# Score tiles between the first head pair's projections, norms two steps a place, a third weight transfer ahead in the mixing, and the sums of A moved into the mixing

## The edit

1. *First pair.* Tiles 0 and 1 are projected as before, but two `bg_step`s now go with each place. Then `bg_flush(2)`, and the projections of tiles 2 and 3 become fillers of `attend`, between the first 16 score tiles of unit 0 (query tile 0 of both heads; query tile 1 of the first head). Phase 0 leaves those 16 of its 80 tiles out. The scores and `pv` of unit 0 wait for the q, k and v of their own query tile instead of those of the last.
2. *First weights.* The load of slot 0 no longer waits for a part of x (`xpart1`) and is cut in two, q and k first, v behind.
3. *Mixing.* `w_next` is called with `ahead = 3`, but for the first block. `sums_of_A((0, 1))` goes behind the third gate turn of the mixing.
4. *Accumulation of the last group of A* (L1224): the same sums, with the loop over 4 neighbouring elements inside and the 128 steps outside.

```diff
-            over = left["w"].get(i % NSLOT, ((("xpart1", 0),), (("xpart11", 0),), (("xpart15", 0),))[i] if i < 3 else ())
+            over = left["w"].get(i % NSLOT, ((), (("xpart11", 0),), (("xpart15", 0),))[i] if i < 3 else ())
...
         def first_unit(tt):
-            pk = yield from qk_group(l, 0, wu, tt, 1, qover, "M")
-            pq = yield from qk_group(l, 0, wu, tt, 0, qover, "M")
-            rope_add(pk, "M", "tmpC")
+            to, tp = ("M", "M") if tt < 2 else ("P", "S")
+            bg_flush(tt)
+            for step in first_groups(tt, to, tp):
+                bg_step()
+                bg_step()
+                yield step
+
+        def first_groups(tt, to, tp):
+            pk = yield from qk_group(l, 0, wu, tt, 1, qover, to)
+            pq = yield from qk_group(l, 0, wu, tt, 0, qover, to)
+            rope_add(pk, tp, "tmpC")
             add("km", l=l, u=0, tt=tt)
-            yield from v_group(l, 0, wu, 4 * tt, toks_of(0), tt, vover, "M")
-            rope_add(pq, "M", "tmpC")
+            yield from v_group(l, 0, wu, 4 * tt, toks_of(0), tt, vover, to)
+            rope_add(pq, tp, "tmpC")
...
-        for tt in range(NT):
-            bg_flush(tt)
-            for _ in first_unit(tt):
-                bg_step()
+        now(first_unit(0))
+        now(first_unit(1))
+        bg_flush(2)
+        attend(tiles_B(l, 0, 0, (0,)) + tiles_B(l, 0, 1, (0,)), Fill(first_unit(2), 24))
+        attend(tiles_B(l, 0, 0, (1,)), Fill(first_unit(3), 24))
         bg_flush()
...
-                tiles = sum((tiles_B(l, u, hd, (qt,)) for qt in range(NT) for hd in range(2)), [])
+                order = [(qt, hd) for qt in range(NT) for hd in range(2)][3 if u == 0 else 0:]
+                tiles = sum((tiles_B(l, u, hd, (qt,)) for qt, hd in order), [])
...
-                attend(tiles, fill, put, (16, 18, 20, 22))
+                attend(tiles, fill, put, (7, 12, 14, 16) if u == 0 else (16, 18, 20, 22))
...
-        sums_of_A((0, 1))
...
-                    wi = w_next(l, T_MIX + c)
+                    wi = w_next(l, T_MIX + c, NSLOT)
...
+                    if (half, c, t2, i) == (0, 0, 1, 2):
+                        sums_of_A((0, 1))
...
-            wO = [w_next(l, T_WO), w_next(l, T_WO + 1)]
+            wO = [w_next(l, T_WO, NSLOT), w_next(l, T_WO + 1)]
...
-                        w.wait_ge("qk%d" % hd, (l, t["u"], 0, 3))
+                        w.wait_ge("qk%d" % hd, (l, t["u"], 0, t["qt"] if t["u"] == 0 else 3))
...
-                        w.wait_ge("vt", (t["l"], t["u"], 12))
+                        w.wait_ge("vt", (t["l"], t["u"], 4 * t["qt"] if t["u"] == 0 else 12))
...
-                        dst = accA[:, hd, :].rearrange("p (i r) -> p r i", r=16)[:, t["r0"]:t["r0"] + 4, :]
+                        dst = accA[:, hd, :].rearrange("p (i r) -> p i r", r=16)[:, :, t["r0"]:t["r0"] + 4]
...
+                        e.dma_start(out=wring[0][:, 0:2048], in_=ws_d[s["t"], :, 0:2048]).then_inc(sem["w0"], C.up("w0", 0, 16))
+                        e.dma_start(out=wring[0][:, 2048:3072], in_=ws_d[s["t"], :, 2048:3072]).then_inc(sem["w0v"], C.up("w0v", 0, 16))
```

More of the change, by code:

```diff
@@ L766 @@
 POOL_SEMS = ("eps", "ropefill", "own0", "own", "ones0", "kmb0", "vmones", "bt0", "vones", "qk0", "y1", "y", "u")
-DMA_SEMS = ("cb", "gcol", "memload", "rope", "kmz", "stored", "aug_set0", "aug_set1", "aug_mq", "augz1", "augz2")
+DMA_SEMS = ("w0v", "cb", "gcol", "memload", "rope", "kmz", "stored", "aug_set0", "aug_set1", "aug_mq", "augz1", "augz2")
 def build_nc():
@@ L910, in pe_program @@
                         w.wait_ge("w%d" % (s["wi"] % NSLOT), s["wi"])
+                        if s["wi"] == 0:
+                            w.wait_ge("w0v", 0)
                         w.wait_ge("h", ((s["l"], "x", 0), s["htt"], 7))
@@ L1221, in dve_program @@
                     else:
-                        dst = accA[:, hd, :].rearrange("p (i r) -> p r i", r=16)[:, t["r0"]:t["r0"] + 4, :]
+                        dst = accA[:, hd, :].rearrange("p (i r) -> p i r", r=16)[:, :, t["r0"]:t["r0"] + 4]
                         w.wait_ge("acc", accn)
-                        e.tensor_tensor(out=dst, in0=bk[:, :].rearrange("p (r i) -> p r i", r=4), in1=dst, op=ALU.add).then_inc(sem["acc"], C.up("acc", i))
+                        e.tensor_tensor(out=dst, in0=bk[:, :].rearrange("p (r i) -> p i r", r=4), in1=dst, op=ALU.add).then_inc(sem["acc"], C.up("acc", i))
                     accn = i
@@ L1279, in pool_program @@
                     name = "w%d" % s["slot"]
+                    if s["i"] == 0:
+                        e.dma_start(out=wring[0][:, 0:2048], in_=ws_d[s["t"], :, 0:2048]).then_inc(sem["w0"], C.up("w0", 0, 16))
+                        e.dma_start(out=wring[0][:, 2048:3072], in_=ws_d[s["t"], :, 2048:3072]).then_inc(sem["w0v"], C.up("w0v", 0, 16))
+                        continue
                     e.dma_start(out=wring[s["slot"]][:, 0:s["n"]], in_=ws_d[s["t"], :, 0:s["n"]]).then_inc(sem[name], C.up(name, s["i"], 16))
```

## The program it belongs to

```
h = RMSNorm(x); z = h @ w_in        # q, k, v of 6 + 6 heads, q of 4 memory heads, 3 gate blocks
A: dilated window attention, 3 groups of 2 heads; the groups are mixed by their softmax denominators
B: 6 heads; each query sees its own block of 256 keys (causal) and 3 past blocks, chosen by q . mean(k)
M: 4 heads over 256 memory tokens
y = sum_i sigmoid(gate_i) * (o_i @ P_i);  x = x + y @ w_out
x = x + relu(RMSNorm(x) @ w_up)^2 @ w_down
```

## Baseline

| | us |
|---|---|
| three runs | 2240.86, 2241.98, 2242.38; median 2241.98 |
| the profiled execution, its own time | 2242.41 |
| its span on the slowest core (core 2; 2227.9 to 2240.9 over the cores) | 2240.9 |
| TensorE busy in the span | 2068.2 (92%) |
| VectorE, ScalarE, GpSimd busy | 1002.5, 866.1, 666.4 |

### Profiler output for the unedited kernel

How to read it: one execution, slowest core, us unless ns; L and a number is a source line. 1 busy time by engine, 2 the same in 40 slices (tenths; PEclk the granted TensorE clock), 3 DMA queues, 4 the chain that set the end, 5 groups by cost and what they waited for, 6 DMA issues and landing times.

```text
span 2240.9 us, 37991 instructions; the slowest of 8 cores (2227.9 to 2240.9 us)
## 1 busy us (share of the span) xinstructions
PE 2068.2 (92%) x12530; PEld 1041.7 (46%) x12748; DVE 1002.5 (45%) x1632; ACT 866.1 (39%) x1574; POOL 666.4 (30%) x586
## 2 busy tenths in 40 slices
PE   4698999898989999999977999989999999999997
PEld 1355666343434444444434566654444444444443
DVE  3555346433425333333575444643343444444336
ACT  4377865422413111111245788652142221111114
POOL 2222232341422333333323122314234233333331
PEclk9799999999999999999988999999999999999998
DMA  8101012643452222222331100144434312222213
GB/s 214 29 2 30 17 34 56 166 73 57 80 100 38 38 38 38 38 38 38 107 98 29 30 17 17 19 155 102 81 63 72 73 27 42 41 40 42 41 20 151
DMA packets 20044, 133.94 MB, mean 60 GB/s; under 512 B 2424, under 2 KB 2552, under 8 KB 12608
## 3 DMA queue, kind: packets, MB, share of 16 engines
q0 software_dynamic: 12672, 85.99, 21.7%
q1 hardware_dynamic: 7184, 45.50, 5.9%
HBM read 200.68 MB, written 16.78 MB: 97 GB/s over the span
## 4 chain that ended last, share of the span: by engine, by line
PE 78%; DVE 6%; issue 5%; POOL 3%; DMA 3%; ACT 2%; SPq 0%; DVEq 0%; ACTq 0%; another core or an unknown queue 0%; POOLq 0%
PE ps L1049 20%; PE ps L1058 18%; PE ps L1020 14%; PE ps L887 4%; PE ps L1040 4%; PE ps L1031 3%; PE ps L957 3%; PE ps L914 3%; POOL set L1288 2%; DMA wr<-wstream 2%; PE ps L998 2%; DVE hT L1148 1%; PE ps L947 1%; DVE tmpB L1166 1%; PE ps L898 1%
## 5 line engine op out<-in xcount | busy, mean ns | idle before, releaser
L1252 DVE TENSOR_TENSOR xT_sb<-ps,xT_sb 128x512 f32<-128x512 f32 x576 | 397.3, 691 | 579.2 <-PE ps L1058 417.5
L1058 PE MATMUL ps<-set,wr 128*128 128x512 bf16 x2008 | 455.2, 379 | 3.4 <-DVE xT_sb L1252 1.3
L1049 PE MATMUL ps<-hT,wr 128*128 128x512 bf16 x2006 | 451.2, 379 | 4.4 <-DVE hT L1148 1.3
L1306 POOL TENSOR_TENSOR set<-set 128x512 bf16<-128x512 bf16 x256 | 271.2, 1060 | 600.1 <-ACT set L1135 600.1
L1135 ACT ACTIVATE set<-ps 128x512 bf16<-128x512 f32 x256 | 152.8, 597 | 680.5 <-PE ps L1049 674.5
L1116 ACT ACTIVATE xT_sb<-ps 128x512 bf16<-128x512 f32 (+1 forms) x624 | 325.1, 547 | 155.0 <-PE ps L949 46.7
L1020 PE MATMUL ps<-hT,wr 128*128 128x512 bf16 x1498 | 363.8, 381 | 11.5 <-DVE tmpC L1247 9.2
L1049 PEld LDWEIGHTS ps<-hT,wr 128*128 128x128 bf16 x2048 | 200.3, 98 | 244.3 <-issue 3.6
L1058 PEld LDWEIGHTS ps<-set,wr 128*128 128x128 bf16 x2048 | 199.9, 98 | 244.3 <-issue 5.9
L887 PE MATMUL ps<-hT,wr 128*128 128x512 bf16 x726 | 221.2, 401 | 56.1 <-DVE hT L1148 41.7
L1020 PEld LDWEIGHTS ps<-hT,wr 128*128 128x128 bf16 x1536 | 150.8, 98 | 192.9 <-issue 14.7
(11 more groups left out here) (107 smaller groups left out, 1986.7 us busy)
## 6 DMA issues: line engine op xcount, KB each, us to landing
wr<-wstream POOLq DMA_DIRECT2D x42, 1024.0 KB, 8.1
wr<-wstream POOLq DMA_DIRECT2D x32, 960.0 KB, 7.7
wr<-wstream POOLq DMA_DIRECT2D x12, 768.0 KB, 7.5
xT_sb<-xT SPq DMA_DIRECT2D x16, 512.0 KB, 18.5
xT_sb<-xT SPq DMA_DIRECT2D x4, 2048.0 KB, 10.4
xspill<-xT_sb SPq DMA_DIRECT2D x4, 2048.0 KB, 8.2
xT_sb<-xspill SPq DMA_DIRECT2D x4, 2048.0 KB, 9.2
outT<-xT_sb SPq DMA_DIRECT2D x16, 512.0 KB, 3.8
```

Source lines behind the costliest of these rows:

```text
L1049: m = e.matmul(banks[s["bank"]][:, :], lhsT=wU[:, kc, s["j"] * 128:(s["j"] + 1) * 128], rhs=hT[:, kc, s["tt"] * 512:(s["tt"] + 1) * 512], ...
L1058: m = e.matmul(banks[s["bank"]][:, :], lhsT=wD[:, jj, s["co"] * 128:(s["co"] + 1) * 128], rhs=uT[s["ui"]][:, jj, :], start=jj == 0, stop=j ...
L1252: e.tensor_tensor(out=dst, in0=banks[s["bank"]][:, :], in1=dst, op=ALU.add).then_inc(sem["x"], C.up("x", i))
L1306: e.tensor_tensor(out=uT[s["ui"]][:, s["j"], :], in0=r, in1=r, op=ALU.mult).then_inc(sem["u"], C.up("u", i))
```

## Timing with the edit

New time over old: 0.9763, so faster.

The changed kernel takes 0.9763 of the time before, 95% interval 0.9739 to 0.9786: about 2189 us, 53 less, where 2181 and 61 less were forecast. In some executions the cores of one die run at a lower granted clock and take longer; times and ratios here are of executions without that. The profiled execution took 2187.91, its span 2186.3 on core 4. The last column is the difference of the means over all eight cores.

The account below looks back on a forecast made before the run. TensorE, busy 92% of the span, was taken as the bound, with time to come from its idle and lower-clock stretches. −31 − 10 − 13.5 + 0 − 7 + 0 = −61.5 from 2242.4 gave 2181 us, range 2166 to 2202.

Parts of the forecast that it names:

- A: Four w_out stages of the mixing: third weight transfer issued one column block earlier, TensorE's wait for weights gone; −31 us.
- B: Entry of the mixing, both layers: sums moved behind the third gate turn, first free gate no longer waits; −10 us.
- C: First pair, layer 0: norm products run ahead of `km`, scores fill TensorE meanwhile, `route` near 81; −13.5 us.
- D: First pair, layer 1: no norm wait to cover, a new score wait behind `sinm` cancels any gain; 0 us.
- the walk behind the second table load: Mixing's entry, layer 0: two new waits, a projection's of 1.8 us and the next block's first gate's of 2 us.
- E: Phase 0, both layers: shorter without the 16 score tiles moved into the first pair; −3.5 us a layer, −7 in all.
- F: Last group's accumulation on VectorE: SBUF neighbours gained, PSUM steps lost, so no change; 0, ±2 us in all.
- The rival with a dearer switch: Mixing's entry: each table switch holds ScalarE 1.28 us more, so the moved sums gain 0; 2191 us, chance 0.02.
- That the interleaving gives nothing: First pair, layer 0: scores waiting for banks hold back projections, its gain falls to 0; 2194 us, chance 0.12.
- That TensorE stays at the lower clock: Phase 0, both layers: thinly spread scores leave TensorE at the lower clock, +119 us; 2300 us, chance 0.03.
- the rival that phase 0 starts at full clock: Scores keep TensorE busy through the first pairs, phase 0's first 6.39 us run at full clock; 2170 us, chance 0.10.
- The rival without an earlier third transfer: Mixing: another wait holds GpSimd, so the third weight transfer isn't earlier and gains 0; 2212 us, chance 0.03.

Follow-up runs that it names:

- the first run: The earlier third weight transfer in the mixing alone, on the kernel before: 0.9873 of before, 2214.1 us.

## Looking back

### Why the prediction was right or wrong

The time lies 8 us above the forecast, inside its range, and the sign held. Of the larger steps, A came about as told; B failed, and C and D came near by errors that cancel. Step by step:

- **A, third weight transfer: right.** -31 forecast, -31.7 in the stages, shown alone by the first run: 29 us at clock 1.00, and nothing late behind the load. The size was read from core 2, where these stages were longer before than on most; the mean fell by 28.2.
- **B, sums of A: wrong in size,** -10 forecast, -2.3 measured, outside the bounds of -5 to -13. The step that failed is the walk behind the second table load: "the projection behind the fourth sigmoid (at 403.7) 1.8 us, and the next block's first gate", 2 us. The first is there, 1.65. The second is 3.45, since the sixth sigmoid has to wait for one of two `tmpA` buffers, of which the walk kept no account (the run with a buffer of its own halves the wait by that buffer alone). And the walk left out that the gate behind such a wait runs its eight matmuls at the lower clock, 3.57 instead of the 1.89 of the run with the turned ring. With the slow matmuls behind it this makes 1.5 and 2.7 of the 4.7 us by which the late projection of layer 0 came later than in the walk. The bounds were mis-summed: "both new waits twice as long" is 3.8 us more in each of two layers, which leaves -2.4 and not -5, and without either wait it is -17.6 and not -13. What was measured lies at the first.
- **C, layer 0's first pair: -13.5 forecast, `route` 13.1 us earlier** (94.64 to 81.56), and the mechanism named, norm products ahead of `km`, is shown. But the gain was counted for tile 1 only, 6.7 us, while the run with the norm steps alone finds 16.7 in the pair from the norm steps alone: tiles 2 and 3 had the same wait. The interleaving, which I took to be free, then put `route` back by 3.2 to 3.7 us (77.9 with the norm steps alone, 81.1 and 81.6 with both). Two misses of opposite sign made the number come out: that was luck.
- **D, layer 1's first pair: 0 forecast, +1.3, for a wrong reason.** "Here all h come early ..., so there is no norm wait to cover" holds for tile 1 alone, the row that was read; the kernel before stood 16.3 us for norm products in this stretch, and the norm steps alone gain 7.8. The foretold new wait, the score behind `sinm` of q, came with 12.8 us, and with the rest of the interleaving took 9.0 back.
- **E, shorter phase 0: -7 forecast, -6.2:** -4.6 and -1.6 on the slowest cores, -4.0 and -2.7 in the mean. By the comparison with the norm steps alone it just about pays, in layer 0, for what the same tiles cost in the first pair, and doesn't in layer 1.
- **F, the accumulation: 0 forecast;** the row fell by 0.35 us, to the end of the bounds, and 1.1 us went from the two tails. The Trainium skill's rule for SBUF (Advanced Engine Details and Errata, "Memory Cachelines", two hits in 16 bytes) agrees with the row; the price in PSUM that I set against it didn't show on VectorE.
- **The table switches.** The rival with a dearer switch falls: the load starts at 384.18, 0.01 behind the end of the exponential (383.54 + 0.63), and the sigmoid at 385.48, 0.02 behind the end of the load (384.18 + 1.28). The 2.66 us with drain that the Trainium skill states (ScalarE: Activation LUTs, "What ACT_TABLE_LOAD costs") don't show here, neither ahead of the load nor between it and the next activation.
- **The rivals.** That the interleaving gives nothing (2194) was right in its mechanism and wrong in its time, since the norm steps gave more than I had credited to both. Its sign showed too: norm products, at 6.9, are still the largest sum of waits in layer 0's first pair, though far under the 25.5 of before. That TensorE stays at the lower clock fell: the first 6.1 us of phase 0 at 0.50, then 0.97, as before; with it falls the rival that phase 0 starts at full clock. The rival without an earlier third transfer falls by A.

```profile
81.56:87.70 6.14, 5.90 (x56) 3.80 (x58) 1.97 (x21) 3.90 (x8) 2.65 (x3) 0.50 0.39 53
87.70:147.00 59.30, 53.58 (x491) 30.97 (x498) 30.24 (x65) 40.25 (x77) 13.33 (x8) 0.97 0.11 23
```

### What to carry to other kernels

When a change bundles a reordering with a cheap edit beside it, price each alone: here the second norm step, one line, gave 25 us, and the elaborate interleaving gave some back. Read a stage on every core before a microsecond or two is put down to a cause. A walk along an engine's queue has to keep account of every ring that it takes from, buffers and banks alike, and a wait on TensorE has to be priced with the matmuls behind it at the lower clock. A wait total by cause must be read stage by stage before one decides which stretch it belongs to: the 41.7 us of norm waits lay in both layers, not in one.

### What was unexpected of the hardware

An addition on VectorE with four neighbours in SBUF and 512-byte steps in PSUM takes 692 ns, as with contiguous operands (689), against 1039 with 64-byte steps in SBUF. And two short waits with one projection between them, 1.65 and 1.69 us (the run with its own buffer), were followed by eight matmuls at the lower clock, 3.48 us at a granted clock of 0.53; with the first of the two alone (the turned ring) the same gate ran in 1.89 at 1.00.
